# Gates in two passes over their sixteen weight slabs, one pass for each half of the tokens

**Profile.** One profiled execution on the slowest core, in us unless ns is written; L12 is line 12 of the kernel. 1 busy time (PEld: TensorE's weight loads), 2 busy tenths in 40 slices (PEclk: granted clock), 3 DMA queues, 4 the chain that ended last, 5 costly groups with the idle time before them and its releaser, 6 DMA issues.

```text
span 2538.6 us, 38179 instructions; the slowest of 8 cores (2524.7 to 2538.6 us)
## 1 busy us (share of the span) xinstructions
PE 2444.6 (96%) x12580; PEld 1218.5 (48%) x12580; DVE 1675.6 (66%) x2749; ACT 508.0 (20%) x797; POOL 345.5 (14%) x313
## 2 busy tenths in 40 slices
PE   5899999999999999999999999999997996999998
PEld 4799644444444444444444444444443442444443
DVE  2578767667676876867768764444447875884755
ACT  1122233333312122121121222222210000000211
POOL 3111121222100000000000000000002221221432
PEclk9899999999999999999999999999998998999999
DMA  9944545445446555556453244554597697659652
GB/s 145 139 106 112 133 110 141 132 111 131 108 75 121 92 104 106 101 93 121 78 102 64 50 103 126 147 130 138 153 315 226 182 298 252 217 179 334 216 194 90
DMA packets 117262, 366.41 MB, mean 144 GB/s; under 512 B 8528, under 2 KB 61904, under 8 KB 87248
## 3 DMA queue, kind: packets, MB, share of 16 engines
q0 software_dynamic: 34256, 151.01, 32.0%
q1 hardware_dynamic: 78496, 183.07, 21.7%
q10 hardware_dynamic: 4320, 29.89, 3.8%
HBM read 368.13 MB, written 130.02 MB: 196 GB/s over the span
## 4 chain that ended last, share of the span: by engine, by line
PE 91%; DMA 6%; another core or an unknown queue 1%; DVE 1%; issue 0%; POOL 0%; SPq 0%; ACT 0%; DVEq 0%; ACTq 0%; POOLq 0%
PE ps L293 72%; PE ps L424 9%; PE ps L310 8%; DMA arena<-g_s 3%; DMA arena<-xT 2%; PE ps L331 1%; DMA arena<-wf_s 1%; PE ps L324 1%; DVE arena L573 0%; DMA mx_s<-arena 0%; POOL arena L936 0%; PE ps L366 0%; DVE arena L920 0%; SPq L1052 0%
## 5 line engine op out<-in xcount | busy, mean ns | idle before, releaser
L293 PE MATMUL ps<-arena 128*128 128x512 bf16 x8960 | 1942.6, 379 | 42.8 <-DVE arena L585 38.4
L293 PEld LDWEIGHTS ps<-arena 128*128 128x128 bf16 x8960 | 875.1, 98 | 1101.5 <-issue 54.6
L573 DVE TENSOR_TENSOR arena<-arena 128x1024 bf16<-128x1024 bf16 x480 | 334.0, 739 | 13.2 <-DMA arena<-wo_s 11.2
L310 PE MATMUL ps<-arena 128*128 128x256 bf16 x2048 | 235.2, 278 | 38.1 <-DMA arena<-xT 36.7
L310 PEld LDWEIGHTS ps<-arena 128*128 128x128 bf16 x2048 | 203.3, 100 | 67.0 <-issue 40.1
L434 ACT ACTIVATE arena<-ps 128x512 f32<-128x512 f32 x160 | 95.5, 597 | 633.7 <-PE ps L293 633.6
L424 PE MATMUL ps<-arena 128*128 128x512 bf16 x1024 | 221.3, 379 | 1.0 <-DMA arena<-wf_s 1.0
L585 DVE TENSOR_TENSOR arena<-ps,arena 128x512 f32<-128x512 f32 x160 | 109.7, 686 | 131.2 <-PE ps L293 131.2
L930 POOL DMA_DIRECT2D arena<-w_q x64 | 34.8, 544 | 1170.2 <-PE ps L293 1122.9
L590 DVE TENSOR_TENSOR arena<-arena,ps 128x512 f32<-128x512 f32 x160 | 110.1, 688 | 98.4 <-PE ps L293 87.1
L595 DVE TENSOR_TENSOR ps<-arena,ps 128x512 f32<-128x512 f32 x160 | 111.3, 696 | 88.3 <-PE ps L293 78.3
(11 more groups left out here) (65 smaller groups left out, 1045.2 us busy)
## 6 DMA issues: line engine op xcount, KB each, us to landing
arena<-w_q POOLq DMA_DIRECT2D x64, 1024.0 KB, 11.2
g_s<-arena SPq DMA_DIRECT2D x32, 1024.0 KB, 10.6
arena<-g_s SPq DMA_DIRECT2D x128, 256.0 KB, 7.0
arena<-wo_s POOLq DMA_DIRECT2D x32, 1024.0 KB, 9.3
y_s<-arena SPq DMA_DIRECT2D x32, 896.0 KB, 6.2
arena<-y_s ACTq DMA_DIRECT2D x28, 1024.0 KB, 21.7
mx_s<-arena SPq DMA_DIRECT2D x64, 256.0 KB, 3.9
arena<-mx_s SPq DMA_DIRECT2D x16, 1024.0 KB, 7.3
```

Of the source, the lines that this page charges most:

```text
L293: m = e.matmul(out, lhs[:, k, :], rhs[:, k, :], start=(k == 0 and not more), stop=(k == 7), skip_group_check=more)
L310: m = e.matmul(ps[:, n % 4, 0:256], xk[:, k // 2, c * 128:(c + 1) * 128], wv[:, k, :], start=(k == 0), stop=(k == KC - 1))
L573: e.tensor_tensor(out=SUMF[sums_of(w)][:, k], in0=plainf(w, ai, aj), in1=plainf(w, bi, bj), op=op).then_inc(s_ws, 1)
```

**Starting point.**

| what | value |
|---|---|
| median of 3 runs | 2551.04 us (2533.59 to 2972.24) |
| profiled execution | 2540.11 us, span 2538.6 us |
| spans of the 8 cores | 2524.7 to 2538.6 us |
| PE busy | 2444.6 us (96%) |
| DVE busy | 1675.6 us (66%) |
| ACT busy | 508.0 us (20%) |
| POOL busy | 345.5 us (14%) |
| chain that ended last | PE 91%, DMA 6%, DVE 1% |
| PE line 293 (quads) | 1942.6 us busy, 42.8 us idle before |

**Task.**

```python
p = jnp.einsum('bsd,dc->bsc', x, w_in[l])          # D_MODEL = 2048, 9 parts of 2048 columns
ua, va, za, xb, cb, bb, zb, ga, gb = jnp.split(p, splits, axis=-1)
ya = chunked_sgu(ua, va, ...) * jax.nn.silu(za)
yb = short_gated_conv(xb, cb, bb, ...) * jax.nn.silu(zb)
gate_a = jax.nn.sigmoid(ga + b_gate[l, :D_MODEL])
gate_b = jax.nn.sigmoid(gb + b_gate[l, D_MODEL:])
merged = (gate_a * jnp.einsum('bse,ed->bsd', ya, w_oa[l])
          + gate_b * jnp.einsum('bse,ed->bsd', yb, w_ob[l]))
out = jnp.einsum('bsd,de->bse', merged, w_out[l])
x = layer_norm(DN_ALPHA * x + out, ln_g[l], ln_b[l])
```

**Change tried.** The order of the gate quads changes. Before, both token halves of a slab follow each other for the first 13 slabs, and the last three slabs are taken first for half 0 and then for half 1. After, quads 96 to 111 take all sixteen slabs for half 0, and quads 112 to 127 all sixteen again for half 1; so each gate slab is loaded and summed twice, and used by one quad each time. The third sums buffer (`SUMS_O[2]`), which slab 15 had for itself, goes. The blocks of branch A for half 0 are loaded from quad 111 instead of 124; those for half 1 stay at quad 127. Both sets of the first gate tiles of branch A are read back after quad 112, where the second set was read after quad 127. The order of the buffers of `XY` follows the slab count.

```diff
-NSLAB = 8 + 64 + 32
+NSLAB = 8 + 48 + 32 + 32
...
-def q_g(s, tp): return 96 + 2 * s + tp if s < 13 else 122 + 3 * tp + s - 13
+def q_g(s, tp): return 96 + 16 * tp + s
...
-def w_g(s): return NV + 48 + s
-def w_o(q): return NV + 64 + q - 128
+def w_g(s, tp): return NV + 48 + 16 * tp + s
+def w_o(q): return NV + 80 + q - 128
...
-W_OWN = w_g(15)
-SUMS_AT[W_OWN] = FIRST_Q[W_OWN] - 1
-
-
-def sums_of(w): return 2 if w == W_OWN else w % 2
...
-    SUMS_O = (R2_O, R2_O + 10240, T_O + 26624)
-    SUMS = [view(o, 10240, BF16, "p (s k c) -> p s k c", s=5, k=8) for o in SUMS_O]
+    SUMS = [view(R2_O + i * 10240, 10240, BF16, "p (s k c) -> p s k c", s=5, k=8) for i in range(2)]
...
-    XY = [view(RAW_O + i * 8192, 8192, F32) for i in (2, 0, 3, 1, 4, 5)]
+    XY = [view(RAW_O + i * 8192, 8192, F32) for i in (0, 1, 3, 2, 4, 5)]
...
-                if q in (124, 127):
+                if q in (111, 127):
                     for at in ((0, 1, 2, 3), (4,), (5,), (6,))[k]:
                         load_y(q // 127, 0, q, at)
...
-            elif w == W_OWN:
-                e.wait_ge(s_ys, 16 * 32)
...
-            if w == NV + 64:
+            if w == NV + 80:
                 e.wait_ge(s_wc, 16 * 24)
-            src = w_v_d[w] if w < NV else w_q_d[w - NV] if w < NV + 64 else wo_s[(w - NV - 64) % 16]
+            if w < NV:
+                src = w_v_d[w]
+            elif w < NV + 80:
+                src = w_q_d[w - NV - (16 if w >= NV + 64 else 0)]
+            else:
+                src = wo_s[(w - NV - 80) % 16]
...
             if q == 112:
                 e.wait_ge(s_ys, 16 * 32)
-                for k in range(4):
-                    load_og(0, 0, k, 0)
-        e.wait_ge(s_q, 7 * 128)
-        for k in range(4):
-            load_og(0, 1, k, 0)
+                for r in range(2):
+                    for k in range(4):
+                        load_og(0, r, k, 0)
```

More of the change, by code:

```diff
@@ L57 @@
     for _s in range(16):
-        SLAB_OF[q_g(_s, _tp)] = w_g(_s)
+        SLAB_OF[q_g(_s, _tp)] = w_g(_s, _tp)
         SIDE_OF[q_g(_s, _tp)] = _tp
@@ L151, in build_program @@
     RAW = [view(RAW_O + i * 8192, 8192, BF16) for i in range(3)]
-    SUMS_O = (R2_O, R2_O + 10240, T_O + 26624)
-    SUMS = [view(o, 10240, BF16, "p (s k c) -> p s k c", s=5, k=8) for o in SUMS_O]
-    SUMF = [view(o, 10240, BF16, "p (s f) -> p s f", s=5) for o in SUMS_O]
+    SUMS = [view(R2_O + i * 10240, 10240, BF16, "p (s k c) -> p s k c", s=5, k=8) for i in range(2)]
+    SUMF = [view(R2_O + i * 10240, 10240, BF16, "p (s f) -> p s f", s=5) for i in range(2)]
     S2 = [view(R2_O + 20480 + i * 2048, 2048, F32) for i in range(2)]
@@ L354, in quad @@
                 e.wait_ge(s_yb[s][0], ysrc)
-            product(b21(q), SUMS[sums_of(w)][:, 1], XR[s][0])
+            product(b21(q), SUMS[w % 2][:, 1], XR[s][0])
             if q >= 2:
@@ L374, in quad @@
             e.wait_ge(s_ws, 5 * (w - NV) + 2)
-            product(b11(q), SUMS[sums_of(w)][:, 0], XR[s][2])
+            product(b11(q), SUMS[w % 2][:, 0], XR[s][2])
             if q < 2:
@@ L384, in quad @@
             e.wait_ge(s_ws, 5 * (w - NV) + 3)
-            product(b22(q), SUMS[sums_of(w)][:, 3], XR[s][5])
+            product(b22(q), SUMS[w % 2][:, 3], XR[s][5])
             e.wait_ge(s_s2, q + 1)
@@ L393, in quad @@
             e.wait_ge(s_ws, 5 * (w - NV) + 4)
-            product(b12(q), SUMS[sums_of(w)][:, 2], XR[s][1], more=True)
+            product(b12(q), SUMS[w % 2][:, 2], XR[s][1], more=True)
             e.wait_ge(s_st, 6 * q + 2)
@@ L398, in quad @@
             e.wait_ge(s_ws, 5 * (w - NV) + 5)
-            product(b11(q), SUMS[sums_of(w)][:, 4], XR[s][6])
+            product(b11(q), SUMS[w % 2][:, 4], XR[s][6])
         v_group(0)
@@ L516, in run_act @@
         for q in range(96, 128):
-            s = SLAB_OF[q] - w_g(0)
+            s = (q - 96) % 16
             i = q - 96
@@ L568, in wsum @@
                 e.wait_ge(s_v, 128)
-            elif w == W_OWN:
-                e.wait_ge(s_ys, 16 * 32)
             else:
                 e.wait_ge(s_q, 7 * LAST_Q[w - 2] + used)
-            e.tensor_tensor(out=SUMF[sums_of(w)][:, k], in0=plainf(w, ai, aj), in1=plainf(w, bi, bj), op=op).then_inc(s_ws, 1)
+            e.tensor_tensor(out=SUMF[w % 2][:, k], in0=plainf(w, ai, aj), in1=plainf(w, bi, bj), op=op).then_inc(s_ws, 1)
         def begin(q):
```

**Forecast.** The prediction took TensorE to set the pace in the gates. A 13 us stop and 2 us of slow clock saved, less 4 us for late slabs, made 11 us off the profiled 2540: 2530 us, range 2514 to 2558.

**After the run.** New time over old: 1.0072, so slower.

The changed kernel takes 2566.17 us (median of 20 runs; the kernel before 2552.48 us, 20 runs). The ratio is 1.0072, 95% interval 1.0045 to 1.0099: slower by 0.7%, some 18 us.

What follows compares the result with a forecast made beforehand.

Steps and rivals of the forecast that it cites:

- two or three slabs late ... make about 4 us: Gates beside the first 7 MB of branch loads: two or three slabs 1 to 3 us over slack, costing about 4 us.
- brings the first gate tiles in long before: Gates' end: early reads remove VectorE's 5.67 us wait for a reloaded gate tile, behind which TensorE stands 13.03 us.
- Its slack for a slab: Gates: VectorE turns to a slab some 13 us after issue; TensorE's need for the result leaves about 4 us more.
- I take the 13 us as gone: Gates' end: TensorE's 13.03 us stop vanishes, and 2 us of slow clock with it.
- So the steady gates hold: Steady gates: slabs landing in 11.2 us, 12.1 at most, fit within one quad's slack, so no loss there.
- The added sums: Gates: 16 more sets of sums of 3.09 us, 49 us on VectorE, fit off the path; VectorE is 46% busy.
- The rival that the prediction priced: Gates: doubled weight traffic beside stores stretches every landing from 11.2 to 18 us; near 2590 us; chance of slower 0.07.

**Why the prediction was wrong.**

The forecast was 2530 us (range 2514 to 2558), 11 us faster. The kernel took 2566 us, 18 us slower by the ratio. The times of kernels below are medians of like runs, those in which every core had a mean clock of 0.983 or more: 2533.4 us before the change, 2551.7 us after it.

**The main cause.** The change loads 7 MB of branch data at quad 111 and reads 2 MB of gate tiles back right after quad 112, while every quad now loads a float32 slab. The DMA engines are full from about 1680 to 1740 us (share 1.00). A gate store behind the tile reads then takes 46.5 us to land, ScalarE waits for its buffer, and TensorE stands for 18.1 us behind ScalarE. With the tile reads moved eight quads later, nothing else, the kernel took 2536.0 us instead of 2551.7, though the engines stayed as full; with the branch load alone moved back to quad 124 it took 2536.6. Either alone gives back 15 us, so it is the meeting of the two.

**The step that failed: "two or three slabs late ... make about 4 us".** This was the whole price that the prediction put on loading the 7 MB beside the gates. For slabs it was right: they landed in 16.8 to 19.4 us in the burst (forecast 18 to 20), and TensorE lost 3.7 us to them on the slowest core. It was wrong to price the burst by slabs only; with the early tile reads it cost 21.8 us of stops there. The prediction never followed the gate stores, though they share the engines with the burst and have a deadline of their own. With two buffers, a store that lands in up to some 28 us costs TensorE nothing (an estimate: the 46.5 us of the late one less the stop of 18.1 us), and in the burst without the tile reads the stores landed in 19.1 us. The prediction also treated the early tile reads as pure gain ("brings the first gate tiles in long before") and did not see that they were issued one quad after the burst. Its slack for a slab was a little wide: 13 and 4 make 17 us, while a slab that landed in 17.9 us cost a stop of 1.8 us, which puts the slack near 16.

**"I take the 13 us as gone".** The forecast took 15 us off for the gates' end, 13 of a stop and 2 of slow clock. The wait for gate tiles there did vanish, but 4.9 us of waits for branch blocks stood in the same place. From 1880 to 1940 us the changed kernel made 248 matmuls and the kernel before 210, which is 8.2 us and not 15. Two further kernels agree, both with the branch load of half 0 at quad 124: with the second set of tiles read early 2536.6 us, without 2545.1, so 8.5 us.

**"So the steady gates hold".** Right: one slab per quad, 280 matmuls in 60 us as before, DMA share 0.77 instead of about 0.5. The added sums fit too: VectorE spent 49 us more on them, and no stop came of it there. But the doubled slabs are not free at the edges. The two passes with their doubled slabs, with the branch loads and tile reads where they had been, made the kernel 11.7 us slower (2545.1 against 2533.4 us). Slabs are then loaded in every quad beside the branch blocks at the gates' end, where no slab had been issued for 48 us before, and the blocks landed in 35.9 and 42.3 us (half 0, half 1) instead of 16.9 and 23.3. TensorE's stops hardly grew in sum (45.1 against 42.8 us), but they came as many small ones, and matmuls between them ran at a granted clock of 0.50. The prediction had no such term.

In sum, step by step: doubled slabs +11.7, early tiles -8.5, burst moved into the early tiles +15.1 (2551.7 less 2536.6), together +18.3 us. In another order the single steps could come out otherwise. The rival that the prediction priced, every slab's landing stretched to 18 us, did not happen: away from the burst the slabs of the gates landed in 11.9 us (median) where they had taken 11.2.

The Trainium skill, page "DMA: Bandwidth & Descriptors", section "Issuing engines are not separate DMA queues", states that transfers started by different engines run on the same 16 DMA engines and interleave. The trace agrees: slabs issued by GpSimd, stores by SyncE and branch blocks by ScalarE together took 94% of the engines between 1690 and 1760 us, and all three slowed down, whoever issued them.

**What to carry to other kernels.**

When a change moves a large load to a quiet place, list every transfer that has a deadline there, stores that free a buffer as well as loads, and what else the same change moves to that place. A transfer that is early by many quads needs no exact spot: keep it away from the burst, since eight quads' delay of the tile reads was worth 15 us here. If a load may take long, spread it: seven blocks in fourteen quads instead of at once brought the doubled-slab kernel level with the kernel before.

**What the runs showed of the hardware that I had not expected.**

The two groups of runs 15 us apart exist with and without the change, and where I looked the difference arose in the first stage. In the profile with the spread burst, core 2 (span 2546.1 us) and core 4 (2524.3 us) did the same work; windows from 100 to 200 us, core 2 first, then core 4:

```profile
100.00:200.00 100.00, 100.00 (x812) 83.94 (x810) 68.52 (x166) 17.30 (x45) 11.54 (x9) 0.81 0.45 104
```

```profile
100.00:200.00 100.00, 100.00 (x974) 90.27 (x972) 77.90 (x196) 20.77 (x54) 13.18 (x10) 1.00 0.51 114
```

Core 2 had a granted clock of 0.81 in this stretch with no stop of TensorE in it: 812 matmuls against 974, which is 16.6 us of core 4's pace. Core 4 stood at the upper level (2.4 GHz, 1.00). From 500 to 1500 us both made 4,662 matmuls. Core 3 of the kernel with single tile reads shows the same stretch, 812 matmuls at 0.81. On core 2 every group of 128 matmuls took 16.98 us up to 190 us, and 14.14 us from 208 us on. A steady 0.81 is neither the lower level (1.2 GHz would be 0.50) nor the upper. The Trainium skill, page "TensorE: Matmul & The Clock Gate", Part 1, tells of a third state at 13/16, 81.2%, set by a peak-current limit for a whole die; the number agrees, but cores 2 and 3 had it here (mean clock 0.978 and 0.980) while cores 0 and 1 of the same die had not (0.991 and 0.990, and a granted clock of 1.00 in this stretch). Why it comes to one pair in some runs, no run here shows.
